# Shifted rows by DMA instead of by matmul, and silus inside the projections, in a two-layer hybrid trunk

## The chip, the cores and the metric

The kernel runs on one core of one Trainium2 chip. The metric is the device time of one execution in microseconds; lower is better. A core has TensorE (PE; PEld is its weight load), VectorE (DVE), ScalarE (ACT), GpSimd (POOL), SyncE (SP) and sixteen DMA engines.

## The reference, cut to what matters

One inference step of a two-layer trunk over 384 tokens (128 context tokens, then 256 latent tokens) of width 1024. Each layer projects the normed tokens, runs two mixers on the columns, projects back and runs a mixture of experts. In layer 0 the columns of the RWKV mixer are first mixed with those of the neighbouring tokens; in layer 1 the columns of the gated DeltaNet mixer go through a short convolution over three neighbouring tokens and a silu, and the mixer's output is multiplied by the silu of another 512 columns, z. Context and latent tokens are separate sequences, so the first and last token of each have a zero neighbour.

```python
def centred_token_shift(x, mu):                       # layer 0, 1792 columns
    xp = jnp.pad(x, ((0, 0), (1, 1), (0, 0)))
    neighbours = 0.5 * (xp[:, :-2] + xp[:, 2:])
    return x + mu * (neighbours - x)

cqkv = jax.nn.silu(centred_depthwise_conv(cqkv, p['c_conv']))      # layer 1, 1536 columns, 3 taps
oc = rms_norm(oc, p['c_onorm']) * jax.nn.silu(heads(cz))           # layer 1, end of the mixer
```

## The kernel before

Everything is float32. The 384 tokens are three tiles of 128 tokens, one token per partition; tile 0 holds the context. The result of the input projection lies in SBUF as `proj0` or `proj1`, 128 partitions x 3 tiles x columns. The engines run programs of their own, written out by hand and tied by semaphores; `end_phase` lets TensorE, ScalarE and VectorE wait for one another.

`projection(l)` walks over blocks of columns (`EVEN_BLOCKS`, `ODD_BLOCKS`, most of them 512 wide) and, in each, over the three tiles; `k` counts these steps, 18 in layer 0 and 24 in layer 1. TensorE runs eight matmuls per step into `bank[k % 6]`; it may start step k when the bank of step k - 6 has been copied out. VectorE copies the even steps to SBUF and ScalarE the odd ones. At fixed steps both also do the head norms of the attention's columns (`head_sums`, `head_norm`, `head_rstds`). SyncE streams the weights, 1 MB per piece, into a ring of six slots; a block of 512 columns takes two pieces, and its slots are free again when the block is through.

After the projection comes a stage of its own. In layer 0 it is `token_shift`: TensorE multiplies the projected columns by 0/1 matrices that move rows up or down by one, in four groups of 448 columns, and VectorE does three operations for each group and tile, 36 in all. In layer 1 it is `convolution`: the same with three groups of 512 columns and separate banks for the row before and the row after, 45 operations on VectorE; then `conv_silu` on ScalarE (one exponential per tile) and, on VectorE, a sum, a reciprocal and a product per tile. Only then does `attend` begin. At the end of `delta`, ScalarE takes the exponential of the z columns into `silu_z`, and VectorE turns it into a silu and multiplies the mixer's output (`mixed`) by it before the output projection may start.

GpSimd clears corners of matrices for the mixers and moves rows for the experts; it is idle during the projections. `mixed` and parts of `arena` behind the projected columns are unused during the projections.

Of the kernel before, what the change touches and what calls it, by code (L numbers as in the profile page):

```python
# [32 lines left out]
P = 128  # L33
D = 1024
J = D // P
TILES = 3
# [133 lines left out]
def build(nc, w, outs):  # L170
    with ExitStack() as ctx:
# [231 lines left out]
        conv_exp = lambda t: arena[:, po1 + 1536 * t:po1 + 1536 * (t + 1)]  # L403
        conv_tmp = arena[:, po1 + 4608:po1 + 5632]
        silu_z = arena[:, po1 + 1536:po1 + 3072].rearrange("p (t n) -> p t n", t=TILES)
# [133 lines left out]
        def _(pe):  # L539
# [75 lines left out]

            def token_shift():

                for b in range(4):
                    cols = slice(XB + 448 * b, XB + 448 * (b + 1))
                    if b >= 2:  # L620
                        pe.wait_ge(sem("near_saved"), b - 1)
                    for t in range(TILES):
                        out = bank[3 * (b % 2) + t][:, 0:448]
                        last = mm(out, C["both"], proj0[:, t, cols], True, t == 0)
                        if t == 1:
                            last = mm(out, C["from_next"], proj0[:, 2, cols], False, True)
                        if t == 2:
                            last = mm(out, C["from_prev"], proj0[:, 1, cols], False, True)
                    last.then_inc(sem("near_ready"), 1)

            def convolution():

                for b in range(3):
                    cols = slice(512 * b, 512 * (b + 1))
                    if b >= 1:
                        pe.wait_ge(sem("near_saved"), 4 + b)
                    for t in range(TILES):
                        mm(bank[t][:, :], C["prev"], proj1[:, t, cols], True, t != 2)
                        if t == 2:
                            mm(bank[t][:, :], C["from_prev"], proj1[:, 1, cols], False, True)  # L640
                        last = mm(bank[3 + t][:, :], C["next"], proj1[:, t, cols], True, t != 1)
                        if t == 1:
                            last = mm(bank[3 + t][:, :], C["from_next"], proj1[:, 2, cols], False, True)
                    last.then_inc(sem("near_ready"), 1)
# [463 lines left out]
            for l in range(LAYERS):  # L1108
                modulation(l)
                norm(2 * l + 1)  # L1110
                projection(l)
                (token_shift if l % 2 == 0 else convolution)()
                end_phase()
                attend(l)
                (rwkv if l % 2 == 0 else delta)()
                output_projection(l)
                norm(2 * l + 2)
                router(l)
                experts(l)
# [3 lines left out]
        def _(act):  # L1123
# [81 lines left out]

            def projection(l):
                proj, _ = proj_of(l)
                k = 0
                for a, b in (EVEN_BLOCKS if l % 2 == 0 else ODD_BLOCKS):
                    for t in range(TILES):  # L1210
                        if k % 2 == 1:
                            act.wait_ge(sem("proj_ready"), 18 * l + k + 1)
                            nc.scalar.copy(*projected(l, t, a, b, bank[k % 6])).then_inc(sem("proj_saved", 1), 1)
                        if k == 7:
                            head_rstds(l)
                        k += 1
                end_phase()
# [17 lines left out]

            def conv_silu():
                for t in range(TILES):
                    act.wait_ge(sem("conv_done"), t + 1)
                    f(conv_exp(t), proj1[:, t, 0:1536], ACT.Exp, scale=-1.0).then_inc(sem("conv_exp_ready"), 1)
# [94 lines left out]
            def delta():  # L1334
# [26 lines left out]
                rsqrt(stats[:, 12:24], 1.0 / P, eps6)  # L1361
                f(silu_z, proj1[:, :, CZ:CZ + 512], ACT.Exp, scale=-1.0).then_inc(sem("head_rstd"), 1)
# [93 lines left out]
            for l in range(LAYERS):  # L1456
# [6 lines left out]
                if l % 2:  # L1463
                    conv_silu()
# [15 lines left out]
        def _(dve):  # L1480
# [115 lines left out]

            def projection(l):
                proj, _ = proj_of(l)
                k = 0
                for a, b in (EVEN_BLOCKS if l % 2 == 0 else ODD_BLOCKS):  # L1600
                    for t in range(TILES):
# [6 lines left out]
                        if k in (8, 10, 12):  # L1608
                            head_norm(l, (k - 8) // 2)
                        k += 1  # L1610
                end_phase()

            def token_shift():
                tmp = attention[0].t1[:, 0:448]
                for b in range(4):
                    dve.wait_ge(sem("near_ready"), b + 1)
                    for t in range(TILES):
                        x = proj0[:, t, XB + 448 * b:XB + 448 * (b + 1)]
                        link(stt(tmp, bank[3 * (b % 2) + t][:, 0:448], 0.5, x, ALU.mult, ALU.subtract))
                        link(tt(tmp, tmp, r_mu[:, 448 * b:448 * (b + 1)], ALU.mult))  # L1620
                        link(tt(x, x, tmp, ALU.add))
                    dve.drain().then_inc(sem("near_saved"), 1)

            def convolution():
                tmp, tmp2 = conv_tmp[:, 0:512], conv_tmp[:, 512:1024]
                for b in range(3):
                    cols = slice(512 * b, 512 * (b + 1))
                    dve.wait_ge(sem("near_ready"), 4 + b + 1)
                    for t in range(TILES):
                        x = proj1[:, t, cols]  # L1630
                        tt(tmp, bank[t][:, :], conv_w[:, 0, cols], ALU.mult)
                        tt(tmp2, bank[3 + t][:, :], conv_w[:, 2, cols], ALU.mult)
                        link(tt(x, x, conv_w[:, 1, cols], ALU.mult))
                        link(tt(x, x, tmp, ALU.add))
                        link(tt(x, x, tmp2, ALU.add))
                    dve.drain().then_inc(sem("near_saved"), 1)  # L1636
                for t in range(TILES):
                    dve.drain().then_inc(sem("conv_done"), 1)
                for t in range(TILES):
                    x = proj1[:, t, 0:1536]  # L1640
                    dve.wait_ge(sem("conv_exp_ready"), t + 1)
                    link(sigmoid_of(conv_exp(t)))
                    link(tt(x, x, conv_exp(t), ALU.mult))
# [169 lines left out]
            def delta():  # L1813
# [96 lines left out]
                link(sigmoid_of(silu_z))  # L1910
                link(tt(silu_z, silu_z, proj1[:, :, CZ:CZ + 512], ALU.mult))
                tt(mixed[:, :, 0:512], mixed[:, :, 0:512], silu_z, ALU.mult).then_inc(sem("mixed_ready"), 1)
# [223 lines left out]
            for l in range(LAYERS):  # L2136
# [3 lines left out]
                (token_shift if l % 2 == 0 else convolution)()  # L2140
# [10 lines left out]
        def _(pool):  # L2151
# [61 lines left out]

            for u, (t, d) in enumerate(RWKV_UNITS):
                clear_corners(r_inverse, u, (d, d))
            experts(0)
            for n, step in enumerate(DELTA_STEPS):
# [52 lines left out]
```

## Time and profile before

Three runs took 2971.26, 2974.65 and 2984.35 us (median 2974.65). The profiled execution took 2977.63 us, its span is 2975.9 us.

| stage | from | to | us |
|---|---|---|---|
| projection, layer 0 | 59.2 | 167.4 | 108 |
| token shift | 167.4 | 195.9 | 28.5 |
| projection, layer 1 | 1633.1 | 1792.0 | 159 |
| convolution and its silu | 1792.0 | 1888.9 | 96.9 |
| end of the delta mixer, from the exponential of z | 2176.8 | 2196.4 | 19.6 |

How to read the rows: times are microseconds from the start of the span. A row of the timeline has the start, the length, the engine, the line in the kernel (often that of a helper), the operation, the tiles (output <- inputs), the shapes as partitions x elements, how often it came in a row, and in brackets how long the engine had been idle and what released it. ACTq rows are DMA issues on ScalarE's queue. In the table of stretches each engine has its busy time and its number of instructions. The view of the DMA gives the packets and bytes of a stretch, by queue: q1 is SyncE's, q10 ScalarE's; the share is that of sixteen engines over the stretch. Its rows of issues give the number, the KB of each and the median time from issue to landing.

### The profile page before, as it was taken

To read this page: it belongs to the slowest core of one execution; us is meant where nothing else is said; L and a number is where in the kernel's file an instruction comes from. 1 tells how busy PE (TensorE), PEld (TensorE's weight loads), DVE (VectorE), ACT (ScalarE), POOL (GpSimd) and SP (SyncE) were. 2 spreads that over 40 slices of the span, in tenths; PEclk is the share of its full clock that TensorE was granted. 3 is DMA by queue.
4 is the path that set the end of the run, shared out by engine and by line. 5 is a ranking of instruction groups with operands and counts; after the bars stand their busy time and mean duration, and the time that the engine had idled before them with its cause. 6 is when DMAs were issued, how large, how long until landed. Compare 5 with 4: busy or idle time off the path is not lost.

```text
span 2975.9 us, 37835 instructions
## 1 busy us (share of the span) xinstructions
PE 2323.1 (78%) x16075; PEld 1573.5 (53%) x16075; DVE 873.4 (29%) x1512; ACT 337.2 (11%) x747; POOL 171.8 (6%) x188
## 2 busy tenths in 40 slices
PE   5978888888568788888882994567767888888882
PEld 1445767666455555555551441346755555555551
DVE  1233333322515111111114125546644311111114
ACT  0012110111000111111110000110001111111110
POOL 0000000000000111111110000000000111111110
PEclk9985787866687899999995997557888899999996
DMA  7220223211102899999994220000001699999995
GB/s 274 99 74 29 88 113 117 114 57 58 35 27 94 298 383 375 388 383 375 375 373 159 85 86 28 22 0 2 9 4 62 231 383 378 378 375 384 380 378 204
DMA packets 123520, 571.19 MB, mean 192 GB/s; under 512 B 27473, under 2 KB 31185, under 8 KB 71889
## 3 DMA queue, kind: packets, MB, share of 16 engines
q1 hardware_dynamic: 85392, 496.07, 43.1%
q0 software_dynamic: 27744, 56.68, 5.2%
q10 hardware_dynamic: 10208, 15.92, 1.6%
q8 instruction: 133, 2.18, 0.3%
q14 instruction: 43, 0.34, 0.0%
HBM read 566.42 MB, written 48.30 MB: 207 GB/s over the span
## 4 chain that ended last, share of the span: by engine, by line
PE 62%; DMA 17%; DVE 14%; issue 3%; ACT 1%; ACTq 1%; PEldq 1%; SPq 0%; PEld 0%; POOL 0%; DVEq 0%; POOLq 0%
PE bank L544 57%; DMA ring<-in_exp_w_up 12%; DVE arena L1491 7%; DMA ring<-in_mod_w 2%; DMA ring<-in_exp_w_down 2%; DVE arena L1508 1%; PE bank L1042 1%; PE bank L676 1%; ACTq L1146 1%; DVE arena L1499 1%; PE bank L1066 1%; DVE mixed L1491 1%; DMA arena<-choice_rows 1%; DVE hT L1496 1%; ACT arena L1134 1%
## 5 line engine op out<-in xcount | busy, mean ns | idle before, releaser
L544 PE MATMUL bank<-ring,arena 128*64 128x256 f32 (+3 forms) x5168 | 938.6, 445 | 139.0 <-DMA ring<-in_exp_w_up 87.0
L544 PEld LDWEIGHTS bank<-ring,arena 128*64 128x64 f32 (+1 forms) x5168 | 572.5, 157 | 468.2 <-issue 361.9
L544 PE MATMUL bank<-arena 64*64 64x64 f32 (+8 forms) x6176 | 489.8, 259 | 50.6 <-DVE arena L1491 34.1
L544 PEld LDWEIGHTS bank<-arena 64*64 64x64 f32 (+5 forms) x6176 | 407.5, 163 | 109.6 <-issue 36.4
L1505 DVE COPY arena<-bank 128x512 f32<-128x512 f32 (+4 forms) x231 | 151.8, 663 | 624.0 <-PE bank L544 554.5
L544 PE MATMUL bank<-ring,hT 128*128 128x512 f32 (+2 forms) x672 | 263.1, 551 | 21.9 <-DVE hT L1496 18.9
L1499 DVE SCALAR_TENSOR_TENSOR arena<-bank,arena 128x256 f32<-128x256 f32 (+2 forms) x96 | 47.5, 495 | 688.7 <-PE bank L544 687.9
L544 PEld LDWEIGHTS bank<-ring,hT 128*128 128x128 f32 x672 | 125.9, 195 | 159.1 <-issue 136.6
L1491 DVE TENSOR_TENSOR arena<-arena 128x512 f32<-128x512 f32 (+9 forms) x175 | 155.4, 909 | 56.9 <-DMA arena<-choice_rows 42.3
L544 PE MATMUL bank<-arena,consts 64*64 64x64 f32 (+5 forms) x516 | 113.6, 419 | 64.7 <-DVEq L1636 20.6
L544 PE MATMUL bank<-hT,ring 128*128 128x384 f32 x384 | 128.0, 495 | 24.1 <-ACT hT L1371 21.8
L2179 POOL DMA_INDIRECT arena<-token_rows,arena x80 | 81.2, 1014 | 1113.6 <-PE bank L1042 655.7
L544 PEld LDWEIGHTS bank<-hT,ring 128*128 128x128 f32 x384 | 105.0, 275 | 45.4 <-ACT hT L1371 22.1
L544 PEld LDWEIGHTS bank<-arena,consts 64*64 64x64 f32 (+2 forms) x516 | 60.0, 212 | 108.4 <-issue 60.8
L1042 PE MATMUL bank<-consts,arena 128*128 128x128 f32 x640 | 100.1, 280 | 16.2 <-DMA arena<-token_rows,arena 16.2
L1491 DVE TENSOR_TENSOR arena<-bank,consts 128x256 f32<-128x256 f32 (+1 forms) x156 | 75.1, 503 | 98.4 <-PE bank L544 98.4
L2185 POOL DMA_INDIRECT choice_rows<-arena x80 | 79.8, 998 | 341.8 <-DVE arena L1505 338.0
L1042 PEld LDWEIGHTS bank<-consts,arena 128*128 128x128 f32 x640 | 75.7, 144 | 39.5 <-issue 36.2
L1491 DVE TENSOR_TENSOR arena<-arena,bank 128x512 f32<-128x512 f32 (+3 forms) x150 | 82.5, 563 | 32.8 <-PE bank L544 31.7
L544 PE MATMUL bank<-ring,cond 128*2 128x256 f32 x768 | 60.4, 462 | 33.4 <-DMA ring<-in_mod_w 33.4
L1134 ACT ACTIVATE arena<-bank 128x256 f32<-128x256 f32 (+3 forms) x104 | 42.8, 424 | 355.5 <-PE bank L544 355.5
L1434 ACT COPY arena<-bank 128x256 f32<-128x256 f32 x80 | 29.8, 372 | 453.6 <-PE bank L1066 453.6
(156 smaller groups left out, 1225.2 us busy)
## 6 DMA issues: line engine op xcount, KB each, us to landing
ring<-in_exp_w_gate SPq DMA_DIRECT2D x128, 1024.0 KB, 10.3
ring<-in_exp_w_up SPq DMA_DIRECT2D x128, 1024.0 KB, 10.0
ring<-in_exp_w_down SPq DMA_DIRECT2D x128, 1024.0 KB, 10.3
ring<-in_mod_w SPq DMA_DIRECT2D x48, 1024.0 KB, 9.5
arena<-choice_rows POOLq DMA_DIRECT2D x6, 3072.0 KB, 11.1
ring<-in_od_w_in SPq DMA_DIRECT2D x14, 1024.0 KB, 8.6
ring<-in_ev_w_in SPq DMA_DIRECT2D x10, 1024.0 KB, 14.7
ring<-in_ev_w_out SPq DMA_DIRECT2D x4, 1024.0 KB, 8.8
```

Source lines behind the costliest of these rows:

```text
L544: return nc.tensor.matmul(out, lhsT, rhs, start=start, stop=stop, **kw)
L676: last = nc.tensor.transpose(bank[2 + u % 2][:, k * P:(k + 1) * P], A.p[:, u % 2, k * P:(k + 1) * P], C["ident"])
L1042: last = nc.tensor.transpose(bank[half][:, c * P:(c + 1) * P], g_x[x.b][:, (4 * half + c) * P:(4 * half + c + 1) * P], C["ident"])
L1066: last = nc.tensor.transpose(bank[4][:, c * P:(c + 1) * P], g_h[x.b][:, c::2], C["ident"])
L1134: return nc.scalar.activation(out, in_, func, **kw)
L1146: act.dma_start(out, in_).then_inc(s, 16)
L1434: nc.scalar.copy(g_ht[x.b], heads(bank[4][:, 0:2 * P], 2)).then_inc(sem("ht_saved"), 1)
L1491: return nc.vector.tensor_tensor(out, a, b, op)
L1499: return nc.vector.scalar_tensor_tensor(out=out, in0=a, scalar=s, in1=b, op0=op0, op1=op1)
L1505: return nc.vector.tensor_copy(out, a)
L2179: nc.gpsimd.indirect_dma_start(g_x[x.b], None, x_rows[l], row(x, 0), bounds_check=NTOK - 1, oob_is_err=False).then_inc(sem("expert_loaded" ...
L2185: nc.gpsimd.indirect_dma_start(y_rows[l], row(x, 1), g_y[x.b], None, bounds_check=TOP_K * NTOK - 1, oob_is_err=False).then_inc(sem("scatte ...
```

## The change

The shift matmuls go. Instead ScalarE's queue copies the projected columns from SBUF to SBUF, once moved down by one partition (`back`) and once up (`ahead`), block by block, while the projection goes on; the row that crosses from tile 1 to tile 2 has a copy of its own, and the rows without a neighbour are cleared once by GpSimd. Two pairs of buffers serve in turn. VectorE does the token shift or the convolution of a block some steps later, inside the projection. In layer 1 ScalarE computes the sigmoid of a block as exp(-ln(1 + exp(-x))) with scratch in `mixed`, and VectorE multiplies it in; the z columns are treated the same way there, so the end of `delta` needs one product. Layer 0's last block of 256 columns is shifted after the projection. The head norms, the copies out of PSUM and the phases stay.

```diff
-        conv_exp = lambda t: arena[:, po1 + 1536 * t:po1 + 1536 * (t + 1)]
-        conv_tmp = arena[:, po1 + 4608:po1 + 5632]
-        silu_z = arena[:, po1 + 1536:po1 + 3072].rearrange("p (t n) -> p t n", t=TILES)
+        near_at = [[(po0, po0 + 1536), (17000, 18536)], [(po1, po1 + 1536), (po1 + 3072, 18700)]]
+        near = [[[arena[:, a:a + 1536].rearrange("p (t n) -> p t n", t=TILES) for a in pair] for pair in sets]
+                for sets in near_at]
+        wide_scratch = [mixed[:, :, :].rearrange("p t n -> p (t n)")[:, 1536 * i:1536 * (i + 1)] for i in range(2)]
+        SHIFTED = [EVEN_BLOCKS[2:], ODD_BLOCKS[2:5]]
+        SHIFT_DONE = [3 * (2 + i) + 2 for i in range(4)]
 ...
-            def token_shift():                # TensorE
-            def convolution():                # TensorE
 ...
+            def saved(eng, l, k):             # ScalarE
+                eng.wait_ge(sem("proj_saved", 0), 9 * l + k // 2 + 1)
+                eng.wait_ge(sem("proj_saved", 1), 9 * l + (k + 1) // 2)
+
+            def load_near(l, i):
+
+                (a, b), n = SHIFTED[l][i], len(SHIFTED[0]) * l + i
+                saved(act, l, SHIFT_DONE[i])
+                act.wait_ge(sem("near_cleared"), l + 1)
+                if i >= 2:
+                    act.wait_ge(sem("near_used"), n - 1)
+                x = proj_of(l)[0][:, :, a:b]
+                back, ahead = (buf[:, :, 0:b - a] for buf in near[l][i % 2])
+                s = sem("near_loaded", i % 2)
+                load(back[1:P, :, :], x[0:P - 1, :, :], s)
+                load(back[0:1, 2, :], x[P - 1:P, 1, :], s)
+                load(ahead[0:P - 1, :, :], x[1:P, :, :], s)
+                load(ahead[P - 1:P, 1, :], x[0:1, 2, :], s)
+
+            def sigmoid_block(i):
+
+                if i < 3:
+                    act.wait_ge(sem("near_used"), len(SHIFTED[0]) + i + 1)
+                else:
+                    saved(act, 1, SHIFT_DONE[3])
+                if i >= 2:
+                    act.wait_ge(sem("silu_done"), i - 1)
+                e = wide_scratch[i % 2].rearrange("p (t n) -> p t n", t=TILES)
+                link(f(e, proj1[:, :, 512 * i:512 * (i + 1)], ACT.Exp, scale=-1.0))
+                link(f(e, e, ACT.Ln, bias=one_col))
+                f(e, e, ACT.Exp, scale=-1.0).then_inc(sem("sigmoid_ready"), 1)
+
             def projection(l):
 ...
                     for t in range(TILES):
+                        if l and k in (12, 15, 18, 20):
+                            sigmoid_block((12, 15, 18, 20).index(k))
+                        for i in range(len(SHIFTED[l])):
+                            if k == SHIFT_DONE[i] + 1:
+                                load_near(l, i)
                         if k % 2 == 1:
 ...
+                if l == 0:
+                    load_near(0, 3)
                 end_phase()
 ...
-            def conv_silu():
 ...
-                rsqrt(stats[:, 12:24], 1.0 / P, eps6)
-                f(silu_z, proj1[:, :, CZ:CZ + 512], ACT.Exp, scale=-1.0).then_inc(sem("head_rstd"), 1)
+                rsqrt(stats[:, 12:24], 1.0 / P, eps6).then_inc(sem("head_rstd"), 1)
 ...
+            def shift_block(i):               # VectorE
+
+                (a, b), (back, ahead) = SHIFTED[0][i], near[0][i % 2]
+                n = b - a
+                x = proj0[:, :, a:b]
+                tmp = wide_scratch[0][:, 0:TILES * n].rearrange("p (t n) -> p t n", t=TILES)
+                dve.wait_ge(sem("near_loaded", i % 2), 64 * (i // 2 + 1))
+                link(tt(tmp, back[:, :, 0:n], ahead[:, :, 0:n], ALU.add))
+                link(stt(tmp, tmp, 0.5, x, ALU.mult, ALU.subtract))
+                link(tt(tmp, tmp, r_mu[:, a - XB:b - XB].unsqueeze(1).broadcast_to([P, TILES, n]), ALU.mult))
+                tt(x, x, tmp, ALU.add).then_inc(sem("near_used"), 1)
+                dve.wait_ge(sem("near_used"), i + 1)
+
+            def convolve_block(i):
+
+                (a, b), (back, ahead) = SHIFTED[1][i], near[1][i % 2]
+                x = proj1[:, :, a:b]
+                tap = lambda k: conv_w[:, k, a:b].unsqueeze(1).broadcast_to([P, TILES, b - a])
+                dve.wait_ge(sem("near_loaded", i % 2), 64 * (i // 2 + 3))
+                tt(back, back, tap(0), ALU.mult)
+                tt(ahead, ahead, tap(2), ALU.mult)
+                link(tt(x, x, tap(1), ALU.mult))
+                link(tt(x, x, back, ALU.add))
+                tt(x, x, ahead, ALU.add).then_inc(sem("near_used"), 1)
+                dve.wait_ge(sem("near_used"), len(SHIFTED[0]) + i + 1)
+
+            def gate_block(i):
+
+                x = proj1[:, :, 512 * i:512 * (i + 1)]
+                dve.wait_ge(sem("sigmoid_ready"), i + 1)
+                tt(x, x, wide_scratch[i % 2].rearrange("p (t n) -> p t n", t=TILES), ALU.mult).then_inc(sem("silu_done"), 1)
+
             def projection(l):
 ...
+                        if l and k in (14, 17, 20, 22):
+                            gate_block((14, 17, 20, 22).index(k))
+                        for i in range(3):
+                            if k == SHIFT_DONE[i] + 3:
+                                (convolve_block if l else shift_block)(i)
                         k += 1
+                if l == 0:
+                    shift_block(3)
+                end_phase()
 ...
-            def token_shift():                # VectorE
-            def convolution():                # VectorE, with the silu
 ...
-                link(sigmoid_of(silu_z))
-                link(tt(silu_z, silu_z, proj1[:, :, CZ:CZ + 512], ALU.mult))
-                tt(mixed[:, :, 0:512], mixed[:, :, 0:512], silu_z, ALU.mult).then_inc(sem("mixed_ready"), 1)
+                tt(mixed[:, :, 0:512], mixed[:, :, 0:512], proj1[:, :, CZ:CZ + 512], ALU.mult).then_inc(sem("mixed_ready"), 1)
 ...
+            def clear_near(l):                # GpSimd
+
+                for back, ahead in near[l]:
+                    nc.gpsimd.memset(back[0:32, :, :], 0.0)
+                    nc.gpsimd.memset(ahead[96:P, :, :], 0.0)
+                pool.drain().then_inc(sem("near_cleared"), 1)
+
+            clear_near(0)
             for u, (t, d) in enumerate(RWKV_UNITS):
                 clear_corners(r_inverse, u, (d, d))
             experts(0)
+            for other in MEMBERS:
+                pool.wait_ge(sem("phase_done", other), 8)
+            clear_near(1)
```

## Rows read from the trace of the kernel before

**Rows 1.** Stretches: us, busy us (instructions) per engine, TensorE clock, DMA share, GB/s.
```profile
59.00:167.00 108.00, 106.65 (x288) 55.02 (x288) 20.67 (x31) 5.27 (x14) 0.00 (x0) 0.98 0.30 109
...
1633.00:1792.00 159.00, 156.44 (x384) 70.85 (x384) 30.12 (x37) 8.19 (x19) 0.00 (x0) 0.97 0.23 80
```

**Rows 2.** Timeline of the token shift, layer 0: start, us, engine, line, operation.
```profile
167.02 0.37 ACT L1213 COPY arena<-bank 128x256 f32<-128x256 f32 x1 [6.53 <-PE bank L544]
...
171.64 0.62 DVE L1499 SCALAR_TENSOR_TENSOR arena<-bank,arena 128x448 f32<-128x448 f32 x1 [7.65 <-PE bank L544]
...
195.02 0.62 DVE L1491 TENSOR_TENSOR arena<-arena 128x448 f32<-128x448 f32 x1
...
195.89 1.09 PE L652 MATMUL bank<-consts,arena 128*128 128x128 f32 x4 [8.18 <-DVEq L255]
```

**Rows 3.** Timeline of the convolution and its silu, layer 1.
```profile
1791.41 0.59 ACT L1213 COPY arena<-bank 128x512 f32<-128x512 f32 x1 [13.15 <-PE bank L544]
...
1849.55 4.23 ACT L1134 ACTIVATE arena<-arena 128x1536 f32<-128x1536 f32 x3 [57.55 <-DVEq L1638]
...
1852.06 9.75 DVE L1508 RECIPROCAL arena<-arena 128x1536 f32<-128x1536 f32 x1
1861.85 1.76 DVE L1491 TENSOR_TENSOR arena<-arena 128x1536 f32<-128x1536 f32 x1
...
1888.90 1.08 PE L652 MATMUL bank<-consts,arena 128*128 128x128 f32 x4 [49.72 <-DVEq L255]
```

**Rows 4.** Timeline of the end of the delta mixer, layer 1.
```profile
2176.69 0.21 ACT L1134 ACTIVATE stats<-stats 128x12 f32<-128x12 f32 x1
2176.81 1.47 ACT L1134 ACTIVATE arena<-arena 128x1536 f32<-128x1536 f32 x1
...
2181.89 0.96 DVE L1495 TENSOR_SCALAR arena<-arena 128x1536 f32<-128x1536 f32 x1
2182.89 9.75 DVE L1508 RECIPROCAL arena<-arena 128x1536 f32<-128x1536 f32 x1
2192.68 1.76 DVE L1491 TENSOR_TENSOR arena<-arena 128x1536 f32<-128x1536 f32 x1
...
2196.38 4.62 PE L893 MATMUL bank<-consts,mixed 128*128 128x128 f32 x24 [26.41 <-DVEq L255]
```

**Rows 5.** Timeline of VectorE in the projections: two copies, two widths of product.
```profile
101.30 0.82 DVE L1491 TENSOR_TENSOR arena<-arena 128x640 f32<-128x640 f32 x1
...
114.04 0.69 DVE L1505 COPY arena<-bank 128x512 f32<-128x512 f32 x1 [7.64 <-PE bank L544]
...
1698.08 0.69 DVE L1505 COPY arena<-bank 128x512 f32<-128x512 f32 x1 [4.52 <-PE bank L544]
...
1698.87 1.22 DVE L1491 TENSOR_TENSOR arena<-arena 128x1024 f32<-128x1024 f32 x1
```

**Rows 6.** DMA from 895 to 912 us: packets and MB; a queue's share; one issue.
```profile
DMA packets 402, 1.60 MB, mean 94 GB/s; under 512 B 16, under 2 KB 16, under 8 KB 400
...
q10 hardware_dynamic: 400, 1.57, 23.0%
...
token_rows<-arena ACTq DMA_DIRECT2D x1, 1536.0 KB, 5.3
```

**Rows 7.** DMA from 1697.5 to 1715 us: two weight pieces of layer 1.
```profile
DMA packets 1057, 2.11 MB, mean 121 GB/s; under 512 B 32, under 2 KB 32, under 8 KB 1056
...
q1 hardware_dynamic: 1056, 2.10, 34.4%
```

**Rows 8.** The page's part 3, whole span, SyncE's queue.
```profile
q1 hardware_dynamic: 85392, 496.07, 43.1%
```

**Rows 9.** DMA of the whole span: the issue with the shortest landing.
```profile
arena<-in_keys_a ACTq DMA_DIRECT2D x1, 64.0 KB, 1.7
```

**Rows 10.** DMA from 110 to 200 us: SyncE's queue.
```profile
q1 hardware_dynamic: 2672, 7.34, 22.6%
```

**Rows 11.** Timeline of ScalarE's queue, parameter loads for layer 1.
```profile
808.94 9.22 ACTq L1146 DMA_DIRECT2D params<-in_c_onorm  x1
```

More of the change, by code:

```diff
@@ L614, in projection @@
                 end_phase()
-            def token_shift():
[L618 to L629, printed above, removed]
-            def convolution():
[L633 to L644, printed above, removed]
             def attend(l):
@@ L1111, in _ @@
                 projection(l)
-                (token_shift if l % 2 == 0 else convolution)()
                 end_phase()
@@ L1234, in load_cached @@
                     load(r_g2, w["b_g2"][0], s)
-            def conv_silu():
-                for t in range(TILES):
-                    act.wait_ge(sem("conv_done"), t + 1)
-                    f(conv_exp(t), proj1[:, t, 0:1536], ACT.Exp, scale=-1.0).then_inc(sem("conv_exp_ready"), 1)
             def attend(l):
@@ L1462, in _ @@
                 projection(l)
-                if l % 2:
-                    conv_silu()
                 end_phase()
@@ L1595, in head_norm @@
                 dve.wait_ge(sem("qk_ready"), TILES * l + t + 1)
+            def shift_block(i):
[24 more added lines that the diff above has]
+                tt(x, x, wide_scratch[i % 2].rearrange("p (t n) -> p t n", t=TILES), ALU.mult).then_inc(sem("silu_done"), 1)
             def projection(l):
-                proj, _ = proj_of(l)
                 k = 0
@@ L1609, in projection @@
                             head_norm(l, (k - 8) // 2)
+                        if l and k in (14, 17, 20, 22):
[3 more added lines that the diff above has]
+                                (convolve_block if l else shift_block)(i)
                         k += 1
+                if l == 0:
+                    shift_block(3)
                 end_phase()
-            def token_shift():
[L1614 to L1622, printed above, removed]
-            def convolution():
[L1625 to L1643, printed above, removed]
             def attend(l):
@@ L2139, in _ @@
                 projection(l)
-                (token_shift if l % 2 == 0 else convolution)()
                 end_phase()
```

## The prediction

> **What bounds the kernel now.** I read the table of stretches first, then the timelines where TensorE pauses, then the DMA views. In the two projections TensorE is the bound and the others rest: 156 of 159 us in layer 1, with VectorE at 30 and ScalarE at 8 [rows 1]. Right behind each projection stands a stage in which TensorE only shifts rows and VectorE works on its output, and everybody waits. In layer 0 the last projection copy ends at 167.4; 36 operations of 0.62 us follow on VectorE, and attention starts at 195.9: 28.5 us [rows 2]. In layer 1 the stage runs from 1792.0 to 1888.9, 96.9 us; three reciprocals of 9.75 us are 29 of them [rows 3]. The third piece ends the delta mixer: between ScalarE's exponential at 2176.8 and the transposes at 2196.4 stand a sum, a reciprocal and a product that serve only the silu of z [rows 4]. These three are on the path; that is the 139 us which the change aims at.
>
> **Part 1, what leaves.** TensorE's shift matmuls and both stages go: 28.5 and 96.9 us if their replacement ends with the projections. In the delta mixer attention to z shrinks to one product: VectorE needs three 128x1536 products (1.76 us each and some 0.03 between them, [rows 3]) from ScalarE's second small operation on; that ends at 2176.9, so transposes start at 2182.5 and not at 2196.4: **-13.9 us**, with one answer.
>
> **Part 2, VectorE's and ScalarE's new work.** A shift of 512 columns is four 128x1536 operations, 7.1 us; the last block (768 elements; 0.82 us for 640 and 1.22 for 1024, so some 0.95 [rows 5]) 3.9. A convolved block is five, 9.0 us; a gate 1.8. A sigmoid on ScalarE is three activations of 1.41 [rows 3] and their links, 4.6 us. In layer 1 that is 34 us more on VectorE beside 30, and 18 on ScalarE beside 8, within 159: hidden, as far as the rows are there in time. POOL's eight small clears run before the program's first need and between 1613 and 1698; their price would have to be over 20 us each to show, so: nothing.
>
> **Part 3, the shifted copies, which decide.** Every block needs two copies SBUF to SBUF of 127 partitions x 3 rows: 381 rows of 2 KB, 780 KB each (the last of layer 0 has 1 KB rows), and two single rows. No row of the trace shows such a copy. The nearest: rows of activations leaving SBUF, 128 partitions x 3 rows of 4 KB, landed after 5.3 us [rows 6]. Its 400 packets are 384 rows and 16 small closing ones; two weight pieces of 512 rows each close with 32 [rows 7]. So each was dealt to sixteen engines and closed on each: 24 rows and 32 rows an engine, equal shares. Per engine that is 1.57 MB in 23.0% of 16 x 17 us, 25.1 GB/s; with 2 KB rows, 2.10 MB in 34.4% of 16 x 17.5 us, 21.8; over all weight loads 24.2 [rows 8].
>
> All these have 128 partitions, which sixteen divides. 127 is prime: equal shares of whole partitions exist only on one engine. The two ends of the cost are therefore a copy in some 5 to 6 us (sixteen engines, uneven shares) and one in 780 KB / 24.2 GB/s = 32.2 us (one engine). I take the one engine, because all that the rows show is equal dealing. The Trainium skill, "DMA: Bandwidth & Descriptors", section "Why a DMA increments its semaphore by 16 and not by 1", says so outright: a DMA from ScalarE's or SyncE's queue uses the largest number up to 16 that divides the slowest dimension on both sides, and its example of 127 partitions gives 1. No run here shows it yet; by it the sum is the one below, against it the first rival's.
>
> Layer 0, with 24.2 GB/s. The first copy is issued when the block's last copy out of PSUM is done, at 114.7 [rows 5], and data flow from some 117 (the shortest landing, 64 KB, is 1.7 us [rows 9]). One engine then has six copies of 32.2 and two of 16.1 us: 225.4. It also carries its sixteenth of the weight pieces, 7.34 MB [rows 10]: 19. It doesn't rest between: the second block's copies need only their own buffers; the third waits for the first shift (7 us after its landing, while the second's copies run), the fourth for the second. Behind the last landing come 3.9 us of VectorE and a barrier: 117 + 225.4 + 19 + 4.2 = 365.6, where attention began at 195.9: **+169.7**.
>
> Layer 1 has no such overlap: ScalarE issues block 1's copies only behind the sigmoid of block 0, which waits for its convolution, and so on. Issue at 1698.8 [rows 5]; three times (2 + 64.4) for the copies; weights beside them, three pairs of pieces at 5.4 and one more pair, 21.6; three convolutions 27; four sigmoids 18.4 (the last of z); the last gate 1.8: 1698.8 + 199.2 + 21.6 + 47.2 = 1966.8, against 1888.9: **+77.9**.
>
> Waits and what stands behind them. VectorE waits for the copies ahead of its next copies out of PSUM, ScalarE for the convolutions, and each holds TensorE when a bank isn't read six blocks later. ScalarE also stands still when its queue is full: one issue took 9.2 us in the trace, behind the parameter loads issued just before it [rows 11]. With 762 rows on one engine I estimate that it is held for most of the 64 us of a pair, some 55. The third pair of layer 1 is asked for at 1881, so TensorE gets the bank for its last three products only at about 1936 and is through at 1957 (three times 6.9 us): still ahead of 1967. In layer 0 it is through at about 188. So these holds cost nothing beside the copies; if the copies were short they wouldn't exist. Weight pieces have two blocks of lead, and the attention and mixers behind the stages are only moved.
>
> **Sum**: +169.7 + 77.9 - 13.9 = +233.7 on the profiled execution's 2977.6, that is 3211; the median of the runs shown is 3 us lower: **3209**.
>
> Bounds within this case: 25.1 GB/s and weights that cost nothing give +143, +50, -14: 3154. 21.8 GB/s gives +197, +102, -14: 3260. I set 3130 to 3275, as an SBUF source with 2 KB rows is in neither row.
>
> **Rivals.** First, the other sign: **sixteen engines carry each copy**. In favour: all rows of the trace; against: no equal shares. Layer 0: the last issue at 169, landing 5 to 6 us later, 3.9 us of shift: attention at some 179, -17. Layer 1: copies land 8 us after their request; the last gate ends at about 1787, ahead of the last PSUM copy at 1792.0, so the stage is gone: -96.8. With -13.9 that is -128: **2847** (copies twice as slow: 2855). It decides by the time of a pair of copies: above some 35 us layer 0's chain ends later than before.
>
> Second, **three engines, one per tile**: 381 rows fall apart into three equal shares along the other dimension too. A pair then takes 21.5 us. Layer 0 ends at about 210 (+14), layer 1 at about 1830 (-59): with -14, **2916**. Against it: the two od_w_in pieces have four rows per partition and still close on sixteen, so dealing went by partitions.
>
> Third, that the **weights queue behind the copies** and TensorE starves. A piece whose sixteenth waits for a whole pair comes 64 us late, its lead is 42. But TensorE is then held by the PSUM banks anyway and has until 1967. It would add some 10 us in layer 1; inside my range.
>
> **Chances**: one engine 0.83, sixteen 0.12, three 0.04, something that comes out level 0.01. So slower by over 0.5% 0.83, within 0.5% (about what a measurement can tell from no change) 0.01, faster 0.16. The one-engine case holds 0.83 and its range nearly all of that, so 3130 to 3275 stands, without the faster cases.
>
> **What the profile after would show.** Right: between some 170 and 360 TensorE idle, DMA share near 0.06 (one of sixteen) and some 24 GB/s; a pair of shifted copies landing 60 to 75 us after issue, ScalarE's queue rows tens of us long; small packets far fewer than 16 per shifted copy; three such waits of VectorE in layer 1. Wrong: landings of 5 to 10 us, attention at 179 and 1792. The delta mixer's end must shrink by 14 us in every case. If copies run on one engine but attention of layer 0 starts far from 366, the rate per engine is the wrong term; if layer 0 fits and layer 1 doesn't, it is the chain of copy, convolution and sigmoid.

## The result and the profile after

| | us |
|---|---|
| kernel before, beside it on the same chip | 2972.95 (2966.51 to 2984.35) |
| changed kernel | 3205.06 (3193.95 to 3208.80) |
| ratio | 1.077, 95% interval 1.0727 to 1.0813 |
| profiled execution, after | 3206.89, span 3205.2 |
| profiled execution, before | 2977.6, span 2975.9 |

The change costs 232 us; 3209 was forecast. Between the two profiled spans lie 229.3 us, and four marks on TensorE's timeline divide them into five stretches without a rest:

| stretch | before | after | difference |
|---|---|---|---|
| start to layer 0's attention | 195.9 | 367.2 | +171.3 |
| to layer 1's projection | 1437.2 | 1442.2 | +5.0 |
| layer 1's projection to its attention | 255.8 | 323.3 | +67.5 |
| to the transposes behind the delta mixer | 307.5 | 294.6 | -12.9 |
| to the end | 779.5 | 777.9 | -1.6 |

First the timeline of layer 0; it answers [rows 2] and [rows 5]. Kept are ScalarE's queue with the shifted copies, VectorE's four waits for them, TensorE's last products and the start of attention.

```profile
114.05 74.83 ACTq L1118 DMA_DIRECT2D arena<-arena  x4
189.64 13.55 PE L547 MATMUL bank<-ring,hT 128*128 128x256 f32 x48 [34.23 <-ACT arena L1222]
190.06 65.63 ACTq L1118 DMA_DIRECT2D arena<-arena  x4
197.93 1.76 DVE L1494 TENSOR_TENSOR mixed<-arena 128x1536 f32<-128x1536 f32 x1 [65.64 <-DMA arena<-arena]
256.39 62.20 ACTq L1118 DMA_DIRECT2D arena<-arena  x4
264.80 1.76 DVE L1494 TENSOR_TENSOR mixed<-arena 128x1536 f32<-128x1536 f32 x1 [54.18 <-DMA arena<-arena]
319.36 37.19 ACTq L1118 DMA_DIRECT2D arena<-arena  x4
327.61 1.76 DVE L1494 TENSOR_TENSOR mixed<-arena 128x1536 f32<-128x1536 f32 x1 [55.21 <-DMA arena<-arena]
362.60 0.96 DVE L1494 TENSOR_TENSOR mixed<-arena 128x768 f32<-128x768 f32 x1 [27.85 <-DMA arena<-arena]
367.21 1.11 PE L625 MATMUL bank<-consts,arena 128*128 128x128 f32 x4 [164.02 <-ACTq L255]
```

Four requests of four copies hold ScalarE's queue for 37 to 75 us each; the landings, at 197.9, 264.8, 327.6 and 362.6, follow one another without a gap, and TensorE waits 164 us for the last. The same for layer 1, the answer to [rows 3]:

```profile
1809.44 22.89 PE L547 MATMUL bank<-ring,hT 128*128 128x512 f32 x48 [9.44 <-DVE hT L1499]
...
1875.31 70.52 ACTq L1118 DMA_DIRECT2D arena<-arena  x4
1954.72 5.10 DVE L1494 TENSOR_TENSOR arena<-arena,params 128x1536 f32<-128x1536 f32 x3 [59.09 <-DMA arena<-arena]
1966.64 61.34 ACTq L1118 DMA_DIRECT2D arena<-arena  x4
2037.11 5.10 DVE L1494 TENSOR_TENSOR arena<-arena,params 128x1536 f32<-128x1536 f32 x3 [64.48 <-DMA arena<-arena]
...
2049.08 54.77 ACTq L1118 DMA_DIRECT2D arena<-arena  x4
2104.62 23.76 PE L547 MATMUL bank<-ring,hT 128*128 128x512 f32 x48 [68.96 <-ACT arena L1222]
2112.64 5.09 DVE L1494 TENSOR_TENSOR arena<-arena,params 128x1536 f32<-128x1536 f32 x3 [60.42 <-DMA arena<-arena]
2132.72 1.09 PE L625 MATMUL bank<-consts,arena 128*128 128x128 f32 x4 [4.34 <-DVEq L255]
```

Here a request comes only after the convolution and the sigmoid of the block before: request, landing, convolution, request. The stretches during two of these waits, beside [rows 1] (us, then busy time of PE, PEld, DVE, ACT and POOL, TensorE's clock, DMA share, GB/s):

```profile
255.00:320.00 65.00, 0.00 (x0) 0.00 (x0) 7.45 (x5) 1.23 (x3) 0.00 (x0) 0.50 0.07 25
2050.00:2104.00 54.00, 0.00 (x0) 0.00 (x0) 1.76 (x1) 0.54 (x2) 0.00 (x0) 0.50 0.07 25
```

TensorE does nothing, its granted clock is 0.50, the lower of its two levels (1.2 of 2.4 GHz), and the sixteen DMA engines together move 25 GB/s at a share of 0.07, one engine's part being 0.0625. The DMA view from 260 to 318 us, when nothing but shifted copies is on the way (to be held against [rows 6] and [rows 7]):

```profile
DMA packets 740, 1.44 MB, mean 25 GB/s; under 512 B 36, under 2 KB 36, under 8 KB 740
q10 hardware_dynamic: 740, 1.44, 6.6%
```

1.44 MB in 58 us are 24.8 GB/s, against 24.2 for one engine of sixteen over all weight loads [rows 8]. The answer to [rows 4], the delta mixer's end:

```profile
2421.59 0.21 ACT L1106 ACTIVATE stats<-stats 128x12 f32<-128x12 f32 x1
...
2425.42 1.76 DVE L1494 TENSOR_TENSOR mixed<-mixed,arena 128x1536 f32<-128x1536 f32 x1
2427.32 4.77 PE L866 MATMUL bank<-consts,mixed 128*128 128x128 f32 x24 [12.45 <-DVEq L255]
```

From the end of the small exponential, 2421.80, to the transposes are 5.5 us; before they were 19.5.

### The profile page after: what moved, and what is told of

Its sections match the earlier page's. It is cut to its first block, busy times and chain, and to the rows that moved or that the text cites. A ratio compares the mean times of both kernels' runs of the same rounds, so it can differ in the third digit from the quotient of the medians.

```text
span 3205.2 us, 37654 instructions
## 1 busy us (share of the span) xinstructions
PE 2299.2 (72%) x15987; PEld 1569.6 (49%) x15987; DVE 829.3 (26%) x1454; ACT 348.6 (11%) x755; POOL 182.8 (6%) x196
## 4 chain that ended last, share of the span: by engine, by line
PE 50%; DMA 19%; DVE 10%; ACTq 4%; issue 3%; ACT 1%; SPq 0%; PEldq 0%; PEld 0%; POOL 0%; DVEq 0%; POOLq 0%
PE bank L547 46%; DMA ring<-in_exp_w_up 11%; DVE arena L1494 6%; DMA arena<-arena 5%; ACTq L1118 4%; PE bank L1015 1%; DMA ring<-in_exp_w_down 1%; PE bank L649 1%; DMA ring<-in_mod_w 1%; DVE mixed L1494 1%; PE bank L1039 1%; DMA arena<-choice_rows 1%; DVE arena L1508 1%; DVE arena L1502 1%; PE bank L742 1%
## 5 line engine op out<-in xcount | busy, mean ns | idle before, releaser
L547 PE MATMUL bank<-arena 64*64 64x64 f32 (+8 forms) x6176 | 497.7, 261 | 49.8 <-DVE arena L1494 33.0
L547 PE MATMUL bank<-ring,hT 128*128 128x512 f32 (+2 forms) x672 | 271.0, 564 | 211.5 <-ACT arena L1222 190.3
L1502 DVE SCALAR_TENSOR_TENSOR arena<-bank,arena 128x256 f32<-128x256 f32 (+1 forms) x84 | 40.0, 476 | 684.6 <-PE bank L547 684.6
L1494 DVE TENSOR_TENSOR arena<-arena 128x1024 f32<-128x1024 f32 (+7 forms) x147 | 138.7, 970 | 52.7 <-DMA arena<-choice_rows 42.2
L547 PE MATMUL bank<-arena,consts 64*64 64x64 f32 (+4 forms) x428 | 72.0, 370 | 38.5 <-ACT arena L1106 17.1
L1494 DVE TENSOR_TENSOR arena<-arena,params 128x512 f32<-128x512 f32 (+3 forms) x35 | 36.9, 1080 | 184.6 <-DMA arena<-arena 184.0
## 6 DMA issues: line engine op xcount, KB each, us to landing
arena<-choice_rows POOLq DMA_DIRECT2D x6, 3072.0 KB, 11.3
```

Source lines behind the costliest of these rows:

```text
L547: return nc.tensor.matmul(out, lhsT, rhs, start=start, stop=stop, **kw)
L1494: return nc.vector.tensor_tensor(out, a, b, op)
L1502: return nc.vector.scalar_tensor_tensor(out=out, in0=a, scalar=s, in1=b, op0=op0, op1=op1)
```

## The experiments

The theory under test: the copies are long because 127 partitions leave one engine; all else in the change is hidden or gains. The rivals: the copies are slow for another reason (their source, the number of rows, any shape that sixteen doesn't divide, ScalarE's queue), or the time is lost elsewhere (the hold of ScalarE's queue, the new work on VectorE and ScalarE).

**112 and 15 instead of 127.** The same bytes, cut so that sixteen and fifteen divide the partitions:

```diff
-load(back[1:P, :, :], x[0:P - 1, :, :], s)
+for p, q in ((0, 112), (112, 127)):
+    load(back[p + 1:q + 1, :, :], x[p:q, :, :], s)
 ...
-load(ahead[0:P - 1, :, :], x[1:P, :, :], s)
+for p, q in ((0, 112), (112, 127)):
+    load(ahead[p:q, :, :], x[p + 1:q + 1, :, :], s)
```

VectorE's waits for a pair of cut copies count six transfers instead of four, here and in the cuts below.

> Each copy of 127 partitions is issued as two, of 112 and of 15 partitions; the same rows, bytes, buffers and waits. Theory: a copy of 127 partitions is carried by one DMA engine at some 24.5 GB/s, and all of the loss follows from that; 112 partitions go on sixteen engines and 15 on fifteen, a pair of shifted copies lands 6 to 9 us after its first issue, attention of layer 0 starts near 179 us, that of layer 1 some 159 us after its projection began, the delta mixer ends 14 us earlier: 2840 to 2860 us. Rival: copying from SBUF to SBUF across partitions is slow itself (some 25 GB/s however many engines): pairs still take 64 us, and the time stays at some 3205. Rival: it is the number of rows (762 of 2 KB) that holds ScalarE's queue; rows are the same here, so issues would still be held for some 60 us per block and layer 1 would stay near +65 us, in all some 2950 to 3000.

Measured: 2851.9 us (2845.2 to 2864.0), ratio to before 0.9562, interval 0.9530 to 0.9593. This is faster than both kernels. Its timeline, layer 0's last two requests, then layer 1:

```profile
157.55 4.58 ACTq L1118 DMA_DIRECT2D arena<-arena  x6
168.42 4.51 ACTq L1118 DMA_DIRECT2D arena<-arena  x6
172.79 1.76 DVE L1496 TENSOR_TENSOR mixed<-arena 128x1536 f32<-128x1536 f32 x1 [7.77 <-DMA arena<-arena]
...
184.32 1.09 PE L625 MATMUL bank<-consts,arena 128*128 128x128 f32 x4 [16.74 <-DVEq L255]
...
1625.93 23.43 PE L547 MATMUL bank<-ring,hT 128*128 128x512 f32 x48 [9.45 <-DVE hT L1501]
...
1786.52 0.59 ACT L1224 COPY arena<-bank 128x512 f32<-128x512 f32 x1 [11.62 <-PE bank L547]
1787.39 0.63 PE L625 MATMUL bank<-consts,arena 128*128 128x128 f32 x4 [0.91 <-ACTq L255]
```

The six requests of a pair now hold the queue 4.5 to 6.4 us, where four held it 37 to 75. In layer 1 attention starts 0.9 us after the last copy out of PSUM: the convolution stage is gone, 161.5 us from the projection's start instead of 255.8 before and 323.3 after. In layer 0 a stage is left: TensorE waits 16.7 us for attention, which starts at 184.3 and not at 195.9; the first rival's 179 was missed by 5 us because the third pair, asked for at 157.55 while weight pieces load, lands only at 172.8, some 15 us later and not 5 to 6. With the same engines doing the same arithmetic, the loss of the changed kernel is its copies and nothing else.

**One layer at a time.** The cut in one layer only; the other keeps 127 at once:

```diff
-load(back[1:P, :, :], x[0:P - 1, :, :], s)
+for p, q in (((0, 127),), ((0, 112), (112, 127)))[l]:     # the other kernel: swapped
+    load(back[p + 1:q + 1, :, :], x[p:q, :, :], s)        # and ahead alike
```

> Layer 0 copies 127 partitions at once, layer 1 112 and 15. If the two stages' losses are separate and add up: attention of layer 0 at 367 us as in the changed kernel, attention of layer 1 159 us after its projection began; some 188 us above the kernel with both split, near 3035 us. If layer 0's engine were also what delays layer 1 (a queue left over), layer 1 would be late too.

> Layer 1 copies 127 partitions at once, layer 0 112 and 15. Separate and additive: attention of layer 0 near 179 us, that of layer 1 323 us after its projection began; some 164 us above the kernel with both split, near 3010 us.

Measured, one execution each: 3040.9 with layer 0 uncut, 2998.0 with layer 1 uncut. The stages show the sizes better than the totals. TensorE in the kernel whose layer 1 alone is uncut:

```profile
183.20 1.09 PE L625 MATMUL bank<-consts,arena 128*128 128x128 f32 x4 [16.36 <-DVEq L255]
...
1609.30 11.12 PE L547 MATMUL bank<-ring,hT 128*128 128x512 f32 x21 [9.45 <-DVE hT L1501]
...
1931.66 1.09 PE L625 MATMUL bank<-consts,arena 128*128 128x128 f32 x4 [5.76 <-DVEq L255]
```

Layer 0 as in the cut kernel (183.2, there 184.3), layer 1 as in the changed kernel (322.4, there 323.3). In the other one layer 0's attention starts at 369.0 (changed kernel 367.2), and layer 1 takes 161.4. So each stage depends on its own copies alone: 369.0 - 184.3 = 185 and 322.4 - 161.5 = 161 us. The totals give 189 and 146: with layer 1 uncut, the part between the stages, which no edit touches, was 15.5 us shorter than in the cut kernel. Over the eleven traces of this document that part, which holds none of the changed work but GpSimd's clears, took between 1417 and 1446 us, so single executions can't be read closer than that; stages can.

**96 and 31.** 31 is prime, so a quarter of the rows should stay on one engine:

```diff
-for p, q in ((0, 112), (112, 127)):
+for p, q in ((0, 96), (96, 127)):
```

> Copies of 96 and 31 partitions. Theory: 31 is prime as 127 is, so 31 x 3 rows of 2 KB (190 KB) go on one engine in 7.8 us, a pair in 15.6 us plus some 3: layer 0's attention near 188 us, layer 1's chain of copy, convolution and sigmoid ends some 12 us behind the projection: some 20 us more than with 112 and 15. Rival (any copy that isn't of 128 or 64 partitions is slow): as slow as 127. Rival (only the total matters, sixteen engines share unevenly): the same time as with 112 and 15.

Measured: 2924.6 us (one execution), 73 above the cut of 112 and 15: the direction was right, the size far off. Attention of layer 0 starts at 212.5 (+28), layer 1 takes 197.4 (+36). Its last pair in layer 1, which has no weights beside it, and the two parts of that wait as stretches:

```profile
1809.66 11.34 ACTq L1118 DMA_DIRECT2D arena<-arena  x6
1831.25 5.10 DVE L1496 TENSOR_TENSOR arena<-arena,params 128x1536 f32<-128x1536 f32 x3 [18.46 <-DMA arena<-arena]
```

```profile
1809.00:1816.00 7.00, 0.00 (x0) 0.00 (x0) 1.76 (x1) 1.97 (x2) 0.00 (x0) 0.50 0.40 110
1818.00:1831.00 13.00, 9.23 (x18) 4.17 (x19) 0.00 (x0) 1.07 (x2) 0.00 (x0) 0.73 0.07 25
```

A first part at many engines, then 13 us at a share of 0.07 and 25 GB/s: the two copies of 31 partitions (2 x 190 KB, estimated at 15.7 us with 24.2 GB/s) share one engine. 21.6 us in all, with no weights beside it; beside weights the pairs took 28 and 38 us in layer 1, and in layer 0, where the next pair is asked for before the last has landed, 35, 43 and 32. The expectation had left that out. The rows agree with a copy on one engine waiting there for that engine's part of everything else; no run here separates the weights from the held queue.

**126 and 1, 125 and 2.** These tell "the largest divisor up to sixteen" from "a multiple of sixteen or one engine":

```diff
-for p, q in ((0, 112), (112, 127)):
+for p, q in ((0, 126), (126, 127)):    # the other one: ((0, 125), (125, 127))
```

> The shifted copies of the changed kernel, cut into 126 partitions and 1 instead of 127 at once; nothing else differs. Theory A (as many engines as the largest number up to 16 that divides the partitions: 126 on 14, 127 on one): 9 partitions of 6 KB an engine, 54 KB at the 24.2 GB/s of one engine, 2.2 us a copy, so this is the version of 112 and 15 again: 2852 us, between 2840 and 2870; no issue holds ScalarE's queue over 7 us for a block. Theory B (whatever isn't a multiple of sixteen goes to one engine): 126 rows wait as 127 did, 32 us a copy, 3205 us, between 3190 and 3215.

> The shifted copies cut into 125 partitions and 2. Theory A: 125 on five engines, 25 partitions of 6 KB each, 150 KB, 6.2 us a copy, 12.4 us a pair without other work and more beside the weights. The busiest engine has 4 us of a pair in the version of 112 and 15 (2852), 18.7 us in that of 96 and 31 (2925) and 64 us in the changed kernel (3205); between these, by straight lines, 13 us give some 2896: 2865 to 2925. Theory B (all or one): 3205. Issues hold ScalarE's queue 10 to 20 us a pair by A, 37 to 75 by B.

Measured: 2857.4 us (2828.6 to 2859.2), ratio 0.9563 (0.9522 to 0.9605), and 2875.1 us (2870.1 to 2887.2), ratio 0.9648 (0.9625 to 0.9671). Theory A both times; B's 3205 is out. One request of layer 0 in each, first 126 and 1, then 125 and 2:

```profile
156.93 4.52 ACTq L1118 DMA_DIRECT2D arena<-arena  x6
```

```profile
157.16 12.88 ACTq L1118 DMA_DIRECT2D arena<-arena  x6
```

The hold of ScalarE's queue grows from 4.5 us to 12.9 (over all pairs 4.5 to 6.4 and 7.8 to 13.4); by theory A the busiest engine has (9 + 1) and (25 + 1) partitions of 6 KB, twice, of a pair, which is an estimated 5.1 and 13.2 us at 24.2 GB/s. The packets below count the engines themselves. 2875 is below the 2896 that straight lines gave: with 125 and 2 layer 0's attention starts at 194.6 and layer 1 takes 172.9, 10 and 11 us more than with 112 and 15. Of an estimated 9 us more on that engine in each full pair, some 59 in all, only these 21 show; the others lie beside the projection.

**The same 127 partitions, asked for by GpSimd.** The requests move to GpSimd's program, under the same waits:

```diff
-                            if k == SHIFT_DONE[i] + 1:     # ScalarE, in the projection
-                                load_near(l, i)
 ...
+            def pool_load(out, in_, s):                        # GpSimd
+                pool.dma_start(out, in_).then_inc(s, 16)
 ...
+            for i in range(4):                                 # layer 1: range(3), load_near(1, i)
+                load_near(0, i)
```

> The changed kernel with its shifted copies, 127 partitions at once as there, asked for by GpSimd instead of ScalarE, each under the same waits; GpSimd has nothing else to do in the projections. Theory C (the single engine comes from how ScalarE's queue cuts a copy, and GpSimd's requests are cut otherwise, over sixteen): copies of some 2 to 6 us, 2850 to 2900 us. Theory D (it comes from the shape whoever asks): each pair still lands 55 to 70 us after its request, and what is gained is only what the hold of ScalarE's queue cost beside that: 3170 to 3205 us, TensorE's waits for banks that ScalarE empties fall from 190 us to under 20 and move to the stage's end.

Measured: 3078.9 us (3068.8 to 3083.7), ratio 1.0327 (1.0300 to 1.0353): neither of the two times. The second request of layer 0 and the wait that ends with its landing, and the DMA views of 228 to 276 us, in which the third pair flows, and of 250 to 270:

```profile
180.70 9.81 POOL L2212 DMA_DIRECT2D arena<-arena  x4 [55.78 <-issue]
...
227.78 1.76 DVE L1474 TENSOR_TENSOR mixed<-arena 128x1536 f32<-128x1536 f32 x1 [34.65 <-DMA arena<-arena]
```

```profile
DMA packets 6208, 1.61 MB, mean 34 GB/s; under 512 B 5826, under 2 KB 5826, under 8 KB 6208
q0 software_dynamic: 6208, 1.61, 16.3%
...
DMA packets 245, 1.00 MB, mean 50 GB/s; under 512 B 0, under 2 KB 0, under 8 KB 245
q0 software_dynamic: 245, 1.00, 12.8%
```

The 5826 small packets are not the data: by the sizes in the trace 5700 of them have 8 bytes, fifteen for each of the 380 packets of 4 KB that carry the two copies. Between 250 and 270 only those flow, 50 GB/s at a share of 12.8%, which is two engines of sixteen at 25 GB/s each, and in the 48 us more than two of them overlap for 1.1 us only. So a copy of 127 partitions is on one engine here too, but the two of a pair flow side by side on two engines, and a pair takes 47 us instead of 64. Theory D had the mechanism right and the time wrong. GpSimd's next request in layer 0 goes out only when the pair before has landed (180.70 after 180.4, 228.12 after 227.8), so the pairs don't overlap; attention of layer 0 starts at 313.5 and layer 1 takes 251.8. Whether the small packets or the 127 partitions cost the time, one more run told:

```diff
-pool_load(back[1:P, :, :], x[0:P - 1, :, :], s)    # against the run before
+for p, q in ((0, 112), (112, 127)):
+    pool_load(back[p + 1:q + 1, :, :], x[p:q, :, :], s)    # and ahead alike
```

> The copies asked for by GpSimd, now cut into 112 and 15 partitions. With 127 at once from GpSimd the kernel took 3079 us, and its pairs flowed at some 50 GB/s in 256-byte packets (21336 packets for 5.4 MB of data). Theory E (the small packets and GpSimd's rate of making them set the 50 GB/s, whatever the shape): pairs still take 45 to 50 us, 3060 to 3095 us. Theory F (127 partitions spread badly there too, 112 and 15 spread well): pairs of 6 to 12 us, 2850 to 2880 us.

Measured: 2840.9 us (2832.3 to 2849.5), ratio 0.9555 (0.9458 to 0.9652): theory F. Layer 0's four pairs are now 1984 packets (the DMA view of 110 to 190 us):

```profile
q0 software_dynamic: 1984, 5.48, 26.6%
```

So GpSimd's queue needs the cut for the same reason. The "256-byte packets" of the expectation are a mean over those of 8 bytes and of 4 KB, and its 50 GB/s are two engines. What the packets of 8 bytes are for stays open. Against the cut on ScalarE's queue (0.9562) this version can't be told apart.

**The silu of z alone.** The kernel before, with sigmoid of z in layer 1's projection and no shifted copies:

```diff
+if l and k == 19:       # ScalarE: e = sigmoid(z) by Exp, Ln, Exp
 ...
+if l and k == 22:       # VectorE: tt(z, z, e, ALU.mult)
 ...
-f(silu_z, proj1[:, :, CZ:CZ + 512], ACT.Exp, scale=-1.0).then_inc(sem("head_rstd"), 1)
 ...
-link(sigmoid_of(silu_z))
-link(tt(silu_z, silu_z, proj1[:, :, CZ:CZ + 512], ALU.mult))
-tt(mixed[:, :, 0:512], mixed[:, :, 0:512], silu_z, ALU.mult).then_inc(sem("mixed_ready"), 1)
+tt(mixed[:, :, 0:512], mixed[:, :, 0:512], proj1[:, :, CZ:CZ + 512], ALU.mult).then_inc(sem("mixed_ready"), 1)
```

> The kernel before with one part of the change: silu of z is computed during layer 1's projection (exponential, logarithm, exponential on ScalarE, a product on VectorE) and the delta rule's end only multiplies by it. No shifted copies. The prediction's term: 19.5 us from the end of the last inverse root to the transposes become 5.5, and nothing is given back, for the projection's other engines have room: 14 us less, about 2959 us (2954 to 2964), ratio 0.995. Rival: the sigmoid delays the copies out of PSUM in the projection and the rest moves the chain: 2966 to 2975, no change.

Measured: 2954.7 us (2937.5 to 2967.9), ratio 0.9933 (0.9911 to 0.9956), that is 13 to 26 us less. The end of the delta mixer:

```profile
2154.41 0.21 ACT L1134 ACTIVATE stats<-stats 128x12 f32<-128x12 f32 x1
...
2160.15 2.15 PE L893 MATMUL bank<-consts,mixed 128*128 128x128 f32 x9 [12.45 <-DVEq L255]
```

From 2154.62 to 2160.15 are 5.5 us, before 19.5: the term of 14 us, and the total contains it. That the median fell by 21 and not by 14 is within the interval; in the profiled execution the part between the stages, which this edit doesn't touch, was 20.7 us shorter than before.

## Why the prediction was right

**Part 1** held for layer 1 and for the delta mixer. Where the copies are short, layer 1's stage is gone (with the cut, attention starts 161.5 us after the start of the projection, whose last copy out of PSUM alone ends at 161.2; at 158.9 before, [rows 1, 3]), and the delta end is shorter by 14.0 us against 13.9. Layer 0's stage only shrinks, from 28.5 to 16.7 us: its last copies don't end with the projection, which was the condition that part 1 named.

**Part 2** held. With short copies no row of the new work stands in front of attention in layer 1; its last gates end at 1782.0, 4.5 us before the last copy out of PSUM begins. In layer 0 the shifts of the last two blocks do (172.8 to 183.9). VectorE's convolution of a block took 8.7 us against 9.0, and from the last landing to attention 20.1.

**Part 3, one engine**, was the step on which all hung. It was argued from shares that must be equal and from 127 being prime. The share of 6.6% at 24.8 GB/s shows the one engine; the cuts show the rule: the times of 112, 126, 125 and 31 partitions are those of sixteen, fourteen, five and one engines, and the packets below agree. The Trainium skill says this in "DMA: Bandwidth & Descriptors", section "Why a DMA increments its semaphore by 16 and not by 1", and these runs agree with it.

The closing packets came as the prediction had said, "far fewer than 16 per shifted copy". Between two closings of the changed kernel (264.2 to 295.6 us), while the first copy of layer 0's third pair and its single row flow, ScalarE's queue alone is at work:

```profile
DMA packets 414, 0.78 MB, mean 25 GB/s; under 512 B 33, under 2 KB 33, under 8 KB 414
```

381 packets are the rows of the copy. The 33 small ones are, by the sizes in the trace, 16 of 128 bytes and 17 of four: the single row of 2 KB goes in sixteen pieces with sixteen closing packets, and the shifted copy closes with one. Over layer 0's eight copies and rows that is 8 x (381 + 33) = 3312. The views of the changed kernel (110 to 366 us) and of those with 112 and 15 (110 to 184), 126 and 1 (110 to 183), 125 and 2 (110 to 194) and 96 and 31 (110 to 212):

```profile
q10 hardware_dynamic: 3312, 5.48, 5.9%
q10 hardware_dynamic: 3552, 5.48, 29.6%
q10 hardware_dynamic: 3440, 5.48, 24.6%
q10 hardware_dynamic: 3360, 5.48, 18.4%
q10 hardware_dynamic: 3440, 5.48, 18.2%
```

An eighth of each, less the 381 rows and the 32 small packets of the single row, is what a shifted copy closes with: 1, 31, 17, 7 and 17. By the rule these are 1, 16 + 15, 14 + 3, 5 + 2 and 16 + 1; the 3, where theory A had one engine, belongs to the one partition left, whose outermost count is its three tiles. The same section of the Trainium skill has this: when a request of ScalarE's or SyncE's queue uses k engines, only these close on it, and the issuing sequencer itself writes the remaining 16 - k increments; one closing packet per shifted copy agrees with k = 1.

**Layer 0**, term by term: first landing 80.9 us after 117 (64.4 and weights of 19 forecast), then 66.9 and 62.8 (64.4 each), the half block 35.0 (32.2; its 1 KB rows went at 22 GB/s between 328 and 362 us), the end 4.6 (4.2). That is +171.3 against +169.7: errors of up to 2.8 us that cancel, which was luck.

**Layer 1**, from the projection's start: first request at 65.9 us (65.7 forecast). From request to landing 79.4, 70.5 and 63.6, together 213.4 against 199.2 + 21.6. The last pair, with no weights beside it, gives the copies' own time: 63.6 and not 66.4, three times 2.8 us less; the excess of the other two, 15.9 + 6.9 = 22.8, is the weights (21.6). Convolution, sigmoid and gates took 44.0 against 47.2. So +67.5 and not +77.9: the time of a pair was put 4% too high, and a chain of three pays that three times, 8.4 of the 10.4 us.

**The holds** were named rightly: a pair held ScalarE's queue 54.8 us where nothing stood beside it (55 estimated) and up to 74.8 beside weights. The time lies in the requests behind a long copy, as the start of layer 1's third pair shows, a shifted copy and its single row:

```profile
2049.08 0.72 ACTq L1118 DMA_DIRECT2D arena<-arena  x1
2049.83 23.99 ACTq L1118 DMA_DIRECT2D arena<-arena  x1
```

Over the seven pairs the requests for shifted copies took 0.7 to 1.3 us and those for single rows 16.7 to 37.2; that the queue is full then, as the prediction has it, no row shows. The claim that they cost nothing was nearer to falling than it looked. TensorE got the bank for its last products at 2104.6, 295 us after the projection's start (303 forecast), and was through at 2128.4, 4.3 us ahead of attention where 10 were forecast; the last copy out of PSUM ended at 2131.5, 0.8 us before the last gate did. In layer 0 TensorE was through at 203 and not 188, with 160 us to spare. TensorE's waits for banks that ScalarE empties come to 190 us in four waits, and none of them moved the end. The third rival didn't come about: TensorE waited for no weights in either projection.

**What the sum left out**: +5.0 between the stages and -1.6 at the end, work that the change doesn't touch. The stretch between the stages varies by more than that from run to run (1417 to 1446 us). The sum was right to within 4 us partly by luck: the 10 us that it had too much in layer 1 stood against these, against 1.6 too little in layer 0 and 1.0 in the stretch that ends with the delta mixer.

## What to carry to other kernels

Ask of every transfer how many engines its outermost count can be dealt to: one partition less than a full tile made a pair of copies land after 63.6 us that lands after 8.4 when it is cut into 112 and 15 (layer 1's third pair in both). A shift by one row wants to be cut into a part that sixteen divides and a small rest (112 and 15), and the rest must not be a large prime (31 cost 73 us, 1 cost nothing). Where a change trades a visible stage for transfers that are meant to be hidden, price the transfer first, on the one engine that it may get, together with that engine's part of everything else and the time for which the issuing queue stands still.

## What the runs showed of the hardware that was not expected

- The request behind a copy on one engine holds the queue, not the copy's own: 16.7 to 37.2 us against 0.7 to 1.3 with 127 partitions. With no weights beside it a pair held the queue 54.8 of the 63.6 us to its landing, with 96 and 31 partitions 11.3 of 21.6. Six requests that spread well took 4.5 to 6.4 us.
- 127 partitions asked for by GpSimd are on one engine per copy too, but the two copies of a pair flow on two engines at once (12.8%, 50 GB/s), a pair in 47 us, with fifteen packets of 8 bytes to each one of 4 KB; 112 and 15 on the same queue gave 2841 us instead of 3079.
- A single row of 2 KB goes in sixteen pieces of 128 bytes and closes sixteen times, while a copy of 127 partitions with 381 such rows closes once.
